# Moving the rotation tables of an S5 recurrence from VectorE to GpSimd

## The chip, the cores and the metric

The kernel runs on one core of a Trainium2 chip. The metric is the device time of one execution in microseconds (us). The core has five engines that take their instructions in order and meet only at semaphores: PE (TensorE, matmuls), DVE (VectorE), ACT (ScalarE), POOL (GpSimd) and SP (SyncE, which here issues most DMAs).

## The reference

One layer: two gated token mixers side by side, then a mixture of 32 experts, on 256 tokens of width 1024 in float32. The part that matters here is the S5 mixer, a complex linear recurrence over time for 32 groups of 64 states:

```python
a_bar = jnp.exp(lam * dt)
bu = lax.complex(jnp.einsum("gnh,blgh->blgn", b_bar.real, uf), jnp.einsum("gnh,blgh->blgn", b_bar.imag, uf))
_, states = lax.associative_scan(_ssm_combine, (a_seq, bu), axis=1)   # s_t = a_bar * s_{t-1} + bu_t
y = einsum(c_re, states.real) - einsum(c_im, states.imag) + d_skip * u
```

Beside it stands a causal convolution of width 3 over 1024 channels (`v = cg * xc`, three taps, times `bg`). Both mixers are gated and go through `w_o`; the result feeds a router and the experts, of which all weights are read (201 MB).

## The kernel before, in words

The 2048 states (32 groups x 64) are 16 steps `t` of 128 partitions, with the 256 time steps along the free axis. A complex recurrence with a_bar = rho * exp(i*theta) is computed as two real ones: the input is turned back by exp(-i*theta*t), two real scans with the factor rho run over time, and the result is turned forward again. The table of cosines and sines that this takes, `rot`, is made for four steps at once by `rotations(b)`, b = 0 to 3, from two tables of 16 powers each: `lowT` (powers 0 to 15 of exp(i*theta)) and `highT` (powers of its 16th), multiplied out to 16 x 16 = 256 time steps. Those are six operations on 128 x 1024 elements (L812 to L817). `rot` has two halves, used in turn; `rtmp` is scratch in x_region.

The order is written out by hand. `mixer_schedule` lays out a list that PE, ACT and DVE all follow: 48 `main(g)` and 18 `s5(t)`, where s5(t) stands behind main(4 + 2t). On PE, a main(g) is one projection of eight matmuls. g = 0 to 23 are three projections for each of the eight convolution tiles j (conv x, B, C), g = 24 to 31 the output projection of the convolution (it reads z_sb, what `conv(j)` on DVE leaves), g = 32 to 47 the gates. s5(t) on PE makes the inputs bu of steps t and t+1 at even t (L1152), and at odd t reads the finished states of steps t-3 and t-2 (L1167).

On DVE, behind the setup of the recurrence and its powers (L775 to L803) come CT (L824), rotations(0), then by the schedule `conv(j)` at g = 3j + 2 and `s5_step(t)`. conv(j) is L834 (one operand in PSUM), L835, L837, L838 (all in SBUF) and L839 (one operand in PSUM), which signals z_ready. s5_step(t) is L851 and L852 (bu in PSUM times cosines and sines; they signal bu_used, which PE waits for before it writes that bank again), L855, L856, two scans L858 and L859, and L864, L865, which signal q_ready. At every fourth step, t = 4, 8 and 12, rotations(b) runs first.

On POOL, `state_sums(t)` waits for q_ready and finishes the turned states with two operations on 128 x 256 (L485, L486), which signal s_ready. DVE waits in step t for s_ready of step t-2 before L864; PE waits for s_ready before L1167.

PE writes conv tile j into the banks of tile j-2 and so waits for z_ready of it; main(24) needs all eight tiles, the last, conv(7), for its eighth matmul. Weights of the mixers and the experts pass through a ring of eight slots, which SP refills as PE counts units_used and expert_units; the first expert loads also wait for the last L1167.

Of the kernel before, what the change touches and what calls it, by code (L numbers as in the profile page):

```python
# [15 lines left out]
P = 128  # L16
# [3 lines left out]
YB = SSM // P  # L20
# [56 lines left out]
def block_kernel(nc, x_in, norm_mix, w_in, conv_w, conv_b, w_conv_out, a_re, a_im, log_dt, b_re, b_im,  # L77
# [5 lines left out]
    ALU = mybir.AluOpType  # L83
# [5 lines left out]
    with ctx:  # L89
# [3 lines left out]
        def sem(name):  # L93
            return ctx.enter_context(nc.semaphore(name))
# [12 lines left out]
        par = sb("par", [P, 2])  # L107
# [32 lines left out]
        rtmp = x_region(0, 4, T)  # L140
# [43 lines left out]
        lowT = s5_region(3072, 2, ST, 16)  # L184
        highT = s5_region(3584, 2, ST, 16)
        extra1 = s5_region(0, UNIT)
        rot_region = region("rot_region", UNIT)
        rot = rot_region(0, 2, 2, 4, T)
# [20 lines left out]
        dve_step = sem("dve_step")  # L209
# [18 lines left out]
        bt_psum = sem("bt_psum")  # L228
        bt_ready = sem("bt_ready")
        ct_ready = sem("ct_ready")  # L230
        rot_ready = sem("rot_ready")
        bu_psum = sem("bu_psum")
        bu_used = sem("bu_used")
        q_ready = sem("q_ready")
# [207 lines left out]
        def _(pool):  # L442
            steps = [0]
# [34 lines left out]
            pool.wait_ge(expo_ready, 1)  # L478
            nc.gpsimd.tensor_tensor(s5c[:, 2, :], eul[:], s5c[:, 1, :], ALU.pow).then_inc(rho_ready, 1)

            def state_sums(t):

                s, sp = s_sb[:, t % 4], sprod[:, t % 2]
                pool.wait_ge(q_ready, t + 1)
                nc.gpsimd.tensor_tensor(s[:, 0, :], s[:, 0, :], sp[:, 1, :], ALU.subtract)  # L485
                nc.gpsimd.tensor_tensor(s[:, 1, :], s[:, 1, :], sp[:, 0, :], ALU.add).then_inc(s_ready, 1)  # L486

            for t in range(ST):
                state_sums(t)

            def route_weights():

                pool.wait_ge(exp_ready, 2)
# [184 lines left out]
        def _(dve):  # L678
            steps = [0]

            def link(ins):

                steps[0] += 1
                ins.then_inc(dve_step, 1)
                dve.wait_ge(dve_step, steps[0])

            V = nc.vector
# [75 lines left out]
            for g in range(2):  # L763
                h = slice(64 * g, 64 * g + 64)
# [8 lines left out]
            for tbl, first in ((lowT, None), (highT, lowT)):  # L773
# [11 lines left out]
                while n < 16:  # L785

                    if n > 1:
                        r, i = power(0, n // 2, tbl), power(1, n // 2, tbl)
# [13 lines left out]
                        link(V.tensor_tensor(t1, lo_i, pr, ALU.mult))  # L802
                        link(V.tensor_tensor(tbl[:, 1, :, n + 1:2 * n], t0, t1, ALU.add))  # L803
                    n *= 2

            def rotations(b):

                lo = [lowT[:, i, 4 * b:4 * b + 4, :].unsqueeze(2).to_broadcast([P, 4, 16, 16]) for i in range(2)]
                hi = [highT[:, i, 4 * b:4 * b + 4, :].unsqueeze(3).to_broadcast([P, 4, 16, 16]) for i in range(2)]
                o = [rot[:, b % 2, i].rearrange("p t (h l) -> p t h l", l=16) for i in range(2)]  # L810
                tmp = rtmp.rearrange("p t (h l) -> p t h l", l=16)
                V.tensor_tensor(o[0], lo[0], hi[0], ALU.mult)  # L812
                link(V.tensor_tensor(tmp, lo[1], hi[1], ALU.mult))
                link(V.tensor_tensor(o[0], o[0], tmp, ALU.subtract))
                V.tensor_tensor(o[1], lo[0], hi[1], ALU.mult)
                link(V.tensor_tensor(tmp, lo[1], hi[0], ALU.mult))
                V.tensor_tensor(o[1], o[1], tmp, ALU.add).then_inc(rot_ready, 1)  # L817
                dve.wait_ge(rot_ready, b + 1)

            dve.wait_ge(dve_step, steps[0])  # L820

            dve.wait_ge(bt_psum, 2)
            for i, (src, scale) in enumerate(((6, 1.0), (7, -1.0))):
                ins = V.tensor_scalar(CT[:, i], bank[src][:].rearrange("p (b n) -> p b n", b=YB), scale, None, ALU.mult)  # L824
            ins.then_inc(ct_ready, 1)
            rotations(0)

            def conv(j):

# [12 lines left out]
            def s5_step(t):  # L842

                b, q = t // 4, t % 4
                cos, sin = rot[:, b % 2, 0, q, :], rot[:, b % 2, 1, q, :]
                if q == 0 and b:
                    rotations(b)
                dve.wait_ge(bu_psum, t + 1)
                bu = bank[4 + t % 2][:].rearrange("p (i t) -> p i t", i=2)
                cos2, sin2 = (w.unsqueeze(1).to_broadcast([P, 2, T]) for w in (cos, sin))  # L850
                V.tensor_tensor(turned[:, 0], bu, cos2, ALU.mult)  # L851
                V.tensor_tensor(turned[:, 1], bu, sin2, ALU.mult).then_inc(bu_used, 1)  # L852
                dve.wait_ge(bu_used, t + 1)
                zin, zst = turned[:, 0], turned[:, 1]
                V.tensor_tensor(zin[:, 0, :], turned[:, 0, 0, :], turned[:, 1, 1, :], ALU.add)  # L855
                link(V.tensor_tensor(zin[:, 1, :], turned[:, 0, 1, :], turned[:, 1, 0, :], ALU.subtract))  # L856
                rho = s5c[:, 2, t:t + 1].to_broadcast([P, T])
                V.tensor_tensor_scan(zst[:, 0, :], rho, zin[:, 0, :], 0.0, ALU.mult, ALU.add)  # L858
                link(V.tensor_tensor_scan(zst[:, 1, :], rho, zin[:, 1, :], 0.0, ALU.mult, ALU.add))  # L859
                if t >= 2:  # L860
                    dve.wait_ge(s_ready, t - 1)
                if t >= 4:
                    dve.wait_ge(q_used, t - t % 2 - 2)
                V.tensor_tensor(s_sb[:, t % 4], zst, cos2, ALU.mult)  # L864
                ins = V.tensor_tensor(sprod[:, t % 2], zst, sin2, ALU.mult)  # L865
                ins.then_inc(q_ready, 1)
                dve.wait_ge(q_ready, t + 1)

            def y_pre(b):

# [498 lines left out]
```

## Time and profile before

| | us |
|---|---|
| median of 3 runs (762.48 to 763.97) | 763.11 |
| the profiled execution | 763.11 |
| its span on the core | 761.2 |
| PE busy | 616.8 (81%) |
| DVE busy | 203.1 (27%) |
| POOL busy | 42.7 (6%) |

The span runs from the first to the last instruction in the profile. Busy shares are means over stages that differ: DVE is busy nine tenths of the time up to about 165 us and hardly at all later; from about 310 us on the DMA engines are busy throughout, at 409 GB/s.

### The profile page before, as it was taken

What the parts mean: (1) busy time and instruction counts of PE and PEld (TensorE: products, weight loads), DVE (VectorE), ACT (ScalarE), POOL (GpSimd) and SP (SyncE); (2) the same over time, 40 slices, a digit from 0 to 9 for tenths busy, and PEclk for the clock granted to TensorE, in tenths of its full rate; (3) what the DMA queues carried; (4) which work ended last, traced back from release to release, by engine and by line L of the source; (5) the groups of instructions that cost most, each with busy time, mean ns of one, the idle gap of its engine ahead of it and who ended that gap; (6) DMA issues with size and microseconds to landing.
All of it is one profiled execution on the core that took longest, in us unless ns stands there. A gap on an engine that the chain in (4) does not pass through costs nothing.

```text
span 761.2 us, 8702 instructions
## 1 busy us (share of the span) xinstructions
PE 616.8 (81%) x3637; PEld 370.0 (49%) x3637; DVE 203.1 (27%) x434; ACT 80.0 (11%) x150; POOL 42.7 (6%) x68
## 2 busy tenths in 40 slices
PE   7999996999999989898955884884795595497573
PEld 7888885778887646253521430430341252143141
DVE  3898989865002144000000000010010000000002
ACT  3100100022210014100110000020000010000001
POOL 5002021211000011000000000000000000000000
PEclk9999999899999999999998998999898899899897
DMA  9984904441774545999999999999999999999991
GB/s 258 380 304 147 331 1 146 186 174 48 290 301 155 220 175 194 404 409 409 409 410 409 410 410 409 409 410 410 410 410 410 409 410 410 410 409 410 410 360 57
DMA packets 76423, 242.26 MB, mean 318 GB/s; under 512 B 9618, under 2 KB 9710, under 8 KB 76398
## 3 DMA queue, kind: packets, MB, share of 16 engines
q1 hardware_dynamic: 75534, 238.77, 80.7%
q10 hardware_dynamic: 864, 3.15, 1.3%
q8 instruction: 17, 0.28, 0.2%
q14 instruction: 8, 0.07, 0.0%
HBM read 240.86 MB, written 1.05 MB: 318 GB/s over the span
## 4 chain that ended last, share of the span: by engine, by line
PE 49%; DMA 37%; SPq 7%; DVE 4%; issue 2%; POOL 1%; ACT 1%; POOLq 0%; DVEq 0%
PE bank L1068 26%; DMA ring<-in_w_down 15%; DMA ring<-in_w_gate 12%; SPq L420 7%; DMA ring<-in_w_up 6%; PE bank L1301 6%; PE bank L1322 4%; PE bank L1180 3%; DMA rot_region<-in_w_down 3%; PE bank L1046 3%; PE bank L1334 1%; PE bank L1274 1%; PE bank L1152 1%; PE bank L1167 1%; PE bank L1228 1%
## 5 line engine op out<-in xcount | busy, mean ns | idle before, releaser
L1301 PE MATMUL bank<-ring,z_region 128*32 128x512 f32 x832 | 117.7, 700 | 87.3 <-DMA ring<-in_w_gate 50.2
L1068 PE MATMUL bank<-x_region,ring 128*128 128x256 f32 x688 | 152.3, 381 | 0.0
L1068 PEld LDWEIGHTS bank<-x_region,ring 128*128 128x128 f32 x688 | 129.6, 190 | 21.6 <-issue 4.0
L1301 PEld LDWEIGHTS bank<-ring,z_region 128*32 128x32 f32 x832 | 25.9, 117 | 175.7 <-DMA ring<-in_w_up 65.8
L1046 PEld LDWEIGHTS bank<-ident 128*128 128x128 f32 x496 | 61.9, 203 | 30.8 <-issue 26.4
L1046 PE MATMUL bank<-ident 128*128 128x128 f32 x496 | 67.2, 292 | 4.3 <-POOL ident L463 4.3
L1002 DVE TENSOR_TENSOR z_region<-z_region,bank 128x512 f32<-128x512 f32 x8 | 8.2, 1027 | 212.8 <-ACT z_region L650 212.8
L1322 PE MATMUL bank<-ring,m_region 128*32 128x512 f32 x320 | 47.8, 724 | 10.4 <-DMA ring<-in_w_down 9.1
L1006 DVE COPY m_region<-bank 128x512 f32<-128x512 f32 x8 | 5.5, 692 | 145.9 <-PE bank L1322 145.9
L1068 PE MATMUL bank<-z_region,ring 128*128 128x256 f32 x128 | 31.5, 405 | 6.3 <-DVE z_region L839 6.3
L1274 PEld LDWEIGHTS bank<-conv_region,h_region 128*128 128x128 f32 x256 | 31.0, 192 | 10.2 <-issue 10.1
L1274 PE MATMUL bank<-conv_region,h_region 128*128 128x128 f32 x256 | 33.4, 279 | 0.0
L1068 PEld LDWEIGHTS bank<-z_region,ring 128*128 128x128 f32 x128 | 25.5, 203 | 12.1 <-DVE z_region L839 6.7
L1334 PE MATMUL bank<-m_region,conv_region 128*128 128x512 f32 x64 | 29.4, 601 | 1.4 <-PE bank L1322 1.4
L1068 PE MATMUL bank<-y_region,ring 128*128 128x256 f32 x128 | 28.8, 380 | 0.6 <-issue 0.6
L1180 PE MATMUL bank<-ring,m_region 128*128 128x512 f32 x64 | 28.7, 593 | 0.3 <-PE bank L1068 0.3
L1068 PEld LDWEIGHTS bank<-y_region,ring 128*128 128x128 f32 x128 | 24.2, 190 | 6.8 <-issue 3.9
L650 ACT ACTIVATE z_region<-bank 128x512 f32<-128x512 f32 x8 | 4.8, 598 | 213.8 <-PE bank L1301 213.8
L515 POOL TENSOR_TENSOR stat<-stat,halfneg 128x1 f32<-128x1 f32 x2 | 1.1, 558 | 457.1 <-DVE stat L695 457.1
L1322 PEld LDWEIGHTS bank<-ring,m_region 128*32 128x32 f32 x320 | 10.3, 119 | 27.8 <-issue 13.7
L1334 PEld LDWEIGHTS bank<-m_region,conv_region 128*128 128x128 f32 x64 | 11.5, 189 | 19.9 <-issue 11.5
L899 DVE TENSOR_TENSOR conv_region<-bank,conv_region 128x256 f32<-128x256 f32 x8 | 3.4, 425 | 66.5 <-PE bank L1068 66.5
(229 smaller groups left out, 464.7 us busy)
## 6 DMA issues: line engine op xcount, KB each, us to landing
ring<-in_w_up SPq DMA_DIRECT2D x28, 2048.0 KB, 23.6
ring<-in_w_gate SPq DMA_DIRECT2D x24, 2048.0 KB, 23.5
ring<-in_w_down SPq DMA_DIRECT2D x20, 2048.0 KB, 23.6
ring<-in_w_in SPq DMA_DIRECT2D x11, 2048.0 KB, 12.9
x_region<-in_w_down SPq DMA_DIRECT2D x8, 2048.0 KB, 23.7
rot_region<-in_w_gate SPq DMA_DIRECT2D x4, 2048.0 KB, 23.2
s_region<-in_w_up SPq DMA_DIRECT2D x4, 2048.0 KB, 23.6
rot_region<-in_w_down SPq DMA_DIRECT2D x4, 2048.0 KB, 23.7
```

The source lines that it names most:

```text
L420: sp.dma_start(dst.rearrange("p (e n) -> p e n", e=PACK), src).then_inc(landed, 16)
L1002: V.tensor_tensor(act_sb.rearrange("p c q -> p q c"), silu.rearrange("p (q c) -> p q c", c=KF), bank[5][:].rearrange("p (q c) -> p q c", c ...
L1046: MM(bank[to][:, 0:P], ident[:], ident[:], start=True, stop=True)
L1068: ins = MM(dst, w[:, k, n * P:(n + 1) * P], rhs[:, k, :], start=k == 0, stop=k == kn - 1)
L1152: ins = MM(bank[4 + n][:, i * T:(i + 1) * T], BT[r, b, i, :], uT[r, b, :], start=True, stop=True)
L1167: ins = MM(bank[6 + b % 2][c, 0:T], CT[:, i, b, c], s_sb[:, (t + n) % 4, i, :], start=i == 0, stop=i == 1)
L1180: ins = MM(bank[4 + 2 * b + h][:], mixed[:, k, b * P:(b + 1) * P], w4(U_WO[k // 4])[:, k % 4, 512 * h:512 * h + 512], start=k == 0, stop=k ...
L1228: ins = MM(bank[2 * b + h][:], ident[:], x_sb[:, b, 512 * h:512 * h + 512], start=True, stop=True)
L1274: ins = MM(bank[GATHER_BANKS[part]][:, at:at + P], h2[:, b, k, :], sel[:, b].rearrange("p e s -> p (e s)"), start=b == 0, stop=b == TB - 1)
L1301: ins = MM(bank[4 + w % 2][q, :], xT[:, k, q], wt[:, e, 512 * kk:512 * kk + 512], start=k == 0, stop=k == KD - 1)
L1322: ins = MM(bank[6 + h][q, :], actT[:, c, q], wt[:, e, 512 * h:512 * h + 512], start=c == 0, stop=c == KF - 1)
L1334: MM(bank[2 * b + h][:], wselT[:, b, :], y_sb[:, 512 * h:512 * h + 512], start=False, stop=True, skip_group_check=True)
```

## The change

`rotations(b)` moves from DVE's program to POOL's. POOL makes rotations 0 and 1 before its first state_sums, and rotations 2 and 3 behind state_sums(3) and state_sums(7). Two semaphores come with it: DVE signals powers_ready when the tables of powers are done, and rot_used behind every fourth step, when half of `rot` may be written again. Each signal hangs on a copy of one element per partition. DVE waits for rot_ready at t = 0, 4, 8, 12. DVE's wait for its own last power (dve_step) ahead of L824 goes.

```diff
@@ block.gpsimd
+            pool.wait_ge(powers_ready, 1)
+
+            def rotations(b):
+                if b >= 2:
+                    pool.wait_ge(rot_used, b - 1)
...
+                nc.gpsimd.tensor_tensor(o[0], lo[0], hi[0], ALU.mult)
+                link(nc.gpsimd.tensor_tensor(tmp, lo[1], hi[1], ALU.mult))
+                link(nc.gpsimd.tensor_tensor(o[0], o[0], tmp, ALU.subtract))
+                nc.gpsimd.tensor_tensor(o[1], lo[0], hi[1], ALU.mult)
+                link(nc.gpsimd.tensor_tensor(tmp, lo[1], hi[0], ALU.mult))
+                nc.gpsimd.tensor_tensor(o[1], o[1], tmp, ALU.add).then_inc(rot_ready, 1)
+                pool.wait_ge(rot_ready, b + 1)
...
+            rotations(0)
+            rotations(1)
             for t in range(ST):
                 state_sums(t)
-
+                if t % 4 == 3 and t // 4 + 2 < YB:
+                    rotations(t // 4 + 2)
@@ block.vector
-            def rotations(b):
...
-            dve.wait_ge(dve_step, steps[0])
+            V.tensor_copy(par[:, 0:1], par[:, 1:2]).then_inc(powers_ready, 1)
...
-            rotations(0)
...
-                if q == 0 and b:
-                    rotations(b)
+                if q == 0:
+                    dve.wait_ge(rot_ready, b + 1)
...
+                if q == 3:
+                    V.tensor_copy(par[:, 0:1], par[:, 1:2]).then_inc(rot_used, 1)
+                    dve.wait_ge(rot_used, b + 1)
```

How the instructions stand, first on DVE from the end of the powers to the first step. Before, the two L824 are CT, L812 to L817 rotation 0, L834 to L839 conv(0), L851 the first of step 0:

```order
L824 TENSOR_SCALAR s_region<-bank 128x512
L812 TENSOR_TENSOR rot_region<-s_region 128x1024
L813 TENSOR_TENSOR x_region<-s_region 128x1024
L814 TENSOR_TENSOR rot_region<-rot_region,x_region 128x1024 [waits dve_step]
L815 TENSOR_TENSOR rot_region<-s_region 128x1024 [waits dve_step]
L816 TENSOR_TENSOR x_region<-s_region 128x1024
L817 TENSOR_TENSOR rot_region<-rot_region,x_region 128x1024 [waits dve_step]
L834 TENSOR_TENSOR conv_region<-bank,conv_region 128x256 [waits xbc_psum,xs_ready,rot_ready]
L835 TENSOR_SCALAR conv_region<-conv_region,cols 128x256 [waits dve_step]
```

Now, at the same place (the copy L827 signals powers_ready; L831 is CT, L840 to L845 conv(0), L857 the first of step 0):

```order
L827 COPY par<-par 128x1 [waits dve_step]
L831 TENSOR_SCALAR s_region<-bank 128x512 [waits bt_psum]
L831 TENSOR_SCALAR s_region<-bank 128x512
L840 TENSOR_TENSOR conv_region<-bank,conv_region 128x256 [waits xbc_psum,xs_ready]
L841 TENSOR_SCALAR conv_region<-conv_region,cols 128x256 [waits dve_step]
L843 SCALAR_TENSOR_TENSOR conv_region<-conv_region,cols 128x256 [waits dve_step]
L844 SCALAR_TENSOR_TENSOR conv_region<-conv_region,cols 128x256 [waits dve_step]
L845 TENSOR_TENSOR z_region<-bank,conv_region 128x256 [waits dve_step]
L857 TENSOR_TENSOR x_region<-bank,rot_region 128x512 [waits bu_psum,rot_ready,z_ready]
```

The six rotation operations are gone between CT and conv(0), and step 0 waits for rot_ready.

On POOL, behind the last operation of the setup (rho, L479), the sums of step 0 and 1 stood before:

```order
L479 TENSOR_TENSOR s5c<-eul,s5c 128x16 [waits expo_ready]
L485 TENSOR_TENSOR h_region<-h_region,s_region 128x256 [waits q_ready]
L486 TENSOR_TENSOR h_region<-h_region,s_region 128x256
L485 TENSOR_TENSOR h_region<-h_region,s_region 128x256 [waits q_ready]
L486 TENSOR_TENSOR h_region<-h_region,s_region 128x256
```

Now (L492 to L497 are a rotation, L504 and L505 the sums of a step; the first rotation has the same six rows and stands ahead of these):

```order
L492 TENSOR_TENSOR rot_region<-s_region 128x1024 [waits rot_ready]
L493 TENSOR_TENSOR x_region<-s_region 128x1024
L494 TENSOR_TENSOR rot_region<-rot_region,x_region 128x1024 [waits pool_step]
L495 TENSOR_TENSOR rot_region<-s_region 128x1024 [waits pool_step]
L496 TENSOR_TENSOR x_region<-s_region 128x1024
L497 TENSOR_TENSOR rot_region<-rot_region,x_region 128x1024 [waits pool_step]
L504 TENSOR_TENSOR h_region<-h_region,s_region 128x256 [waits q_ready,rot_ready]
L505 TENSOR_TENSOR h_region<-h_region,s_region 128x256
```

The sums of step 0 stand behind twelve operations of 128 x 1024 now, and those of steps 4 and 8 behind six more each.

## Rows read from the trace of the kernel before

**Rows 1.** The chain of waits in order of time: start us, us, what.
```profile
113.54 1.23 DVE rot_region L812
...
370.16 23.73 DMA ring<-in_w_up
```

**Rows 2.** Timeline of PE: start, us, engine, line, operation [idle before <-releaser].
```profile
62.16 1.13 PE L1152 MATMUL bank<-u_region,s_region 32*128 32x256 f32 x8
...
123.64 3.19 PE L1068 MATMUL bank<-z_region,ring 128*128 128x256 f32 x14
133.17 1.22 PE L1068 MATMUL bank<-z_region,ring 128*128 128x256 f32 x2 [6.34 <-DVE z_region L839]
134.32 2.07 PE L1152 MATMUL bank<-u_region,s_region 32*128 32x256 f32 x8
136.33 9.03 PE L1068 MATMUL bank<-z_region,ring 128*128 128x256 f32 x32
...
146.28 7.17 PE L1068 MATMUL bank<-z_region,ring 128*128 128x256 f32 x32
```

**Rows 3.** Busy us per stretch: PE, PEld, DVE, ACT, POOL; PEclk, DMA share, GB/s.
```profile
132.00:136.00 4.00, 2.83 (x10) 1.68 (x10) 1.05 (x3) 0.38 (x1) 0.00 (x0) 0.50 1.05 386
...
140.00:144.00 4.00, 4.00 (x20) 3.53 (x19) 3.90 (x8) 0.69 (x2) 1.42 (x2) 0.99 0.51 205
...
240.00:250.00 10.00, 10.00 (x33) 5.95 (x32) 2.47 (x6) 0.38 (x1) 0.00 (x0) 1.00 0.01 2
```

**Rows 4.** Timeline of SP's queue: the first expert load.
```profile
194.31 0.40 SPq L420 DMA_DIRECT2D rot_region<-in_w_gate  x1
```

**Rows 5.** Timeline of DVE, last power, first rotation, first conv, first step.
```profile
37.33 0.27 DVE L803 TENSOR_TENSOR s_region<-ptmp 128x112 f32<-128x112 f32 x1
...
38.90 1.21 DVE L812 TENSOR_TENSOR rot_region<-s_region 128x1024 f32<-128x1024 f32 x1
...
46.20 0.42 DVE L834 TENSOR_TENSOR conv_region<-bank,conv_region 128x256 f32<-128x256 f32 x1
...
48.61 0.69 DVE L851 TENSOR_TENSOR x_region<-bank,rot_region 128x512 f32<-128x512 f32 x1
```

**Rows 6.** Timeline of DVE, the three idle times between 38 and 130 us.
```profile
62.36 0.42 DVE L834 TENSOR_TENSOR conv_region<-bank,conv_region 128x256 f32<-128x256 f32 x1 [1.48 <-PE bank L1068]
...
75.17 0.42 DVE L834 TENSOR_TENSOR conv_region<-bank,conv_region 128x256 f32<-128x256 f32 x1 [0.92 <-PE bank L1068]
...
111.14 0.42 DVE L834 TENSOR_TENSOR conv_region<-bank,conv_region 128x256 f32<-128x256 f32 x1 [1.32 <-PE bank L1068]
```

**Rows 7.** Timeline of POOL, operations of 512 and of 64 elements.
```profile
280.05 1.28 POOL L508 TENSOR_TENSOR h_region<-x_region,u_region 128x512 f32<-128x512 f32 x1 [94.58 <-DVE x_region L910]
...
297.93 0.29 POOL L500 TENSOR_TENSOR conv_region<-conv_region,rs 128x64 f32<-128x64 f32 x1
```

**Rows 8.** Timeline of all engines, 145.6 to 151.1 us, POOL's sums beside rotation 3.
```profile
146.42 1.22 DVE L812 TENSOR_TENSOR rot_region<-s_region 128x1024 f32<-128x1024 f32 x1
146.46 1.77 POOL L485 TENSOR_TENSOR h_region<-h_region,s_region 128x256 f32<-128x256 f32 x1 [3.73 <-DVE s_region L865]
147.56 1.75 DVE L813 TENSOR_TENSOR x_region<-s_region 128x1024 f32<-128x1024 f32 x1
148.19 1.70 POOL L486 TENSOR_TENSOR h_region<-h_region,s_region 128x256 f32<-128x256 f32 x1
```

**Rows 9.** Timeline of all engines, 53.3 to 55.8 us, POOL's sums beside conv(1).
```profile
53.37 0.42 DVE L834 TENSOR_TENSOR conv_region<-bank,conv_region 128x256 f32<-128x256 f32 x1
53.41 0.72 POOL L485 TENSOR_TENSOR h_region<-h_region,s_region 128x256 f32<-128x256 f32 x1 [37.72 <-DVE s_region L865]
...
54.09 0.78 POOL L486 TENSOR_TENSOR h_region<-h_region,s_region 128x256 f32<-128x256 f32 x1
54.32 0.83 DVE L837 SCALAR_TENSOR_TENSOR conv_region<-conv_region,cols 128x256 f32<-128x256 f32 x1
55.19 0.48 DVE L838 SCALAR_TENSOR_TENSOR conv_region<-conv_region,cols 128x256 f32<-128x256 f32 x1
```

More of the change, by code:

```diff
@@ L230, in block_kernel @@
         ct_ready = sem("ct_ready")
+        powers_ready = sem("powers_ready")
         rot_ready = sem("rot_ready")
+        rot_used = sem("rot_used")
         bu_psum = sem("bu_psum")
@@ L479, in _ @@
             nc.gpsimd.tensor_tensor(s5c[:, 2, :], eul[:], s5c[:, 1, :], ALU.pow).then_inc(rho_ready, 1)
+            pool.wait_ge(powers_ready, 1)
+            def rotations(b):
+                if b >= 2:
+                    pool.wait_ge(rot_used, b - 1)
+                lo = [lowT[:, i, 4 * b:4 * b + 4, :].unsqueeze(2).to_broadcast([P, 4, 16, 16]) for i in range(2)]
+                hi = [highT[:, i, 4 * b:4 * b + 4, :].unsqueeze(3).to_broadcast([P, 4, 16, 16]) for i in range(2)]
+                o = [rot[:, b % 2, i].rearrange("p t (h l) -> p t h l", l=16) for i in range(2)]
+                tmp = rtmp.rearrange("p t (h l) -> p t h l", l=16)
+                nc.gpsimd.tensor_tensor(o[0], lo[0], hi[0], ALU.mult)
[5 more added lines that the diff above has]
+                pool.wait_ge(rot_ready, b + 1)
             def state_sums(t):
@@ L804, in _ @@
                     n *= 2
-            def rotations(b):
[L808 to L818, printed above, removed]
-            dve.wait_ge(dve_step, steps[0])
+            V.tensor_copy(par[:, 0:1], par[:, 1:2]).then_inc(powers_ready, 1)
             dve.wait_ge(bt_psum, 2)
```

## The prediction, made before the changed kernel was run

> **What bounds the kernel now.** I read the chain of waits first. Until the expert stage it is almost all PE (TensorE); VectorE (DVE) stands in it in one stretch only, from the third rotation (113.54 us) to the last convolution [rows 1]. PE's own timeline says why: PE is busy without a gap until 126.83 us, then idles 6.34 us for z_region of L839, which is conv(7) on DVE, and the work behind the gap is slow [rows 2]. The stretches give the granted clock there as 0.50 and later 0.99, that is 1.2 GHz and then 2.4 GHz again, after the idle time [rows 3]. What it costs: 1.22 us for two matmuls that take 0.22 each, 2.07 for 1.13, 9.03 for 7.17 [rows 2], together 3.6 us. So DVE owes PE at most 6.3 + 3.6 = 9.9 us. Behind that PE runs through again.
>
> A shift of PE at 133 us reaches the end. The expert loads are issued as PE releases slots (the first at 194.31 [rows 4]); the DMA engines stand still at 240 to 250 us (share 0.01 [rows 3]), so there is no backlog of transfers that could absorb or hide it; the chain passes to DMA only at 370.16 us [rows 1], and those transfers were released by PE too. I count every microsecond of PE before 302 us as one microsecond of the end.
>
> **What leaves DVE.** A rotation is six 128x1024 operations, L812 to L817. The first runs from 38.90 us to the conv at 46.20 [rows 5]: 7.30 us. Three of them (0, 1, 2) lie ahead of conv(7), so 21.9 us leave the stretch of DVE that PE waits for. That is what speaks for the change. DVE had only 1.48 + 0.92 + 1.32 us of idle time in it [rows 6].
>
> **What POOL (GpSimd) pays for one.** POOL does 128x64 in 0.29 and 128x512 in 1.28 us [rows 7], 128x256 in 0.72 [rows 9]: 2.2 ns for each further element, in both steps, the first with a broadcast operand as the rotations have. The operation of 128x1024 is not in the trace. Estimate: 1.28 + 512 x 2.19 ns = 2.40 us. Bounds: above, four times the 256 row, 2.88; below, DVE's own 1.22 us [rows 8]. I take 2.40, since three sizes lie on the line. A rotation alone is then 6 x 2.40 = 14.4 us against 7.3. The Trainium skill (GPSIMD Engine Reference, section 3.1) has 4497 ns for a two-input operation on 2048 float32 elements. Half of it would be 2.25 us, and the sum below would come out 3.6 us lower; the trace's line would give 4.64 us at 2048.
>
> **The two engines do not run side by side.** In the one place where POOL's sums meet a rotation they alternate strictly [rows 8]. DVE's L812 ends at 147.64 us; POOL's L485, begun at 146.46, ends at 148.23, 0.59 later, and takes 1.77 us where it takes 0.72 elsewhere [rows 9]. L813 ends 1.08 after that, POOL's L486 0.58 after L813. So each holds the other off for its whole working part: on POOL 0.59 of 0.72 us, on DVE 1.08 of 1.22 for 1024 elements. The small operations of conv behave alike: L837 takes 0.83, where L838, an operation of the same form, takes 0.48, and ends 0.28 after L486 ends [rows 9]. Where DVE has one operand in PSUM there is no such effect: L834 takes 0.42 us beside L485 [rows 9], as it does with POOL idle [rows 5]; L851 and L852 have operands of that kind. In a step of the recurrence that leaves six blocked operations (L855, L856, both scans, L864, L865), in a conv three (L835, L837, L838). For the scans no row shows it; if they were exempt, the sum would be 4.7 us lower.
>
> One round of the alternation is thus POOL's 2.40 - 0.12 = 2.28 us plus DVE's 0.27 (256 elements) or 0.53 (512), and one DVE operation gets through for each POOL operation.
>
> **The sum,** as lateness of DVE against the trace of before.
> - Rotation 0 begins on POOL at 37.9, when the powers are done (37.33 + 0.27 [rows 5], the copy and the signal), with conv(0) beside it. 14.4 us and 0.3 for conv's operations: ready at 52.6. Step 0 began at 48.61 [rows 5]: +4.0.
> - Rotation 1 follows at once and meets step 0. Six rounds: 6 x 2.28 + 2 x 0.27 + 4 x 0.53 = 16.3 us, where the step took 4.76 (48.61 [rows 5] to 53.37 [rows 9]). Step 0 ends at 69.1: +15.7. PE arrives at its second L1152 at 62.2 [rows 2] and waits for bu_used until 73.2.
> - The idle time ahead of conv(2) and conv(3), 2.4 us, goes; new collisions with the sums (0.4) and PE, which is late and at half clock after its wait of 11 us (0.5 to 0.7), take part of it back: -1.3, so +14.4 at conv(3).
> - Rotation 2 follows the sums of step 3, beside conv(3) and step 4. These take 7.2 us alone. Now: 0.9 for L834 and L835; six parts of POOL with five of DVE between them, 6 x 2.28 + 4 x 0.27 + 0.53 = 15.3 (the operations with a PSUM operand run beside them); then 0.5 for L859's part and 1.3 for L864 and L865. That is 18.0 us, +10.8. The old rotation 1, behind conv(3), is gone: -7.3. +17.9.
> - The idle 1.32 us ahead of conv(6) go: -1.1. +16.8.
> - Rotation 3 meets conv(6) and step 8 in the same way, 0.3 us later in the conv, behind the sums of step 7: +11.1; the old rotation 2 is gone: -7.3. +20.6 at step 8, and the same at conv(7).
>
> POOL's order matters in this: the sums of step 0 stand behind rotation 1 (69 us, when step 0 is done anyway), and those of step 4 behind rotation 2. Step 6 needs them, not step 5, so that costs nothing more. The small copies (powers_ready, rot_used) are 0.15 us each and count for nothing. Old rotation 3 lay at 146 to 155 us [rows 8], where PE waited for nothing, so its removal gains nothing, while the new one moves into the stretch that binds. PE then idles some 10 us for conv(7) instead of 6.3 and pays the 3.6 us of clock once, as before. Everything behind follows by +20.6.
>
> The profiled execution took 763.11 us, of which 761.2 are its span, and that is also the median. **Forecast: 763.1 + 20.6 = 783.7 us.** Twenty-four POOL operations stand in the sum, so each 0.1 us of one is worth 2.4 us.
>
> **Rivals.**
> 1. *The engines overlap after all; faster.* Then 21.9 us leave DVE's stretch, DVE is done with conv(7) before PE asks, and PE gets back both the wait and the clock: 763.1 - 9.9 = 753.2 us. POOL would keep up: rotations 0 and 1 end at about 67, the sums of steps 0 and 1 by 70, about when PE's first L1167 reads them. For it: L834, untouched [rows 9]. Against it: L813, two SBUF operands, 1.75 instead of 1.22 us [rows 8]. The Trainium skill (Advanced Engine Details and Errata, VectorE Performance Modes) names only VectorE instructions in a two-port mode as blocked by GpSimd. By that only L835 would meet POOL here and the result would be this rival's; L813 is a tensor_tensor and is blocked, so the trace disagrees.
> 2. *POOL's price decides.* The sum crosses zero where an operation of 1024 elements takes some 1.5 us: 24 rounds x (2.40 - 1.52) = 21 us. At DVE's 1.22 us the result would be about 755. For it, only that a longer operation might lose less at its start; against it the line of three sizes [rows 7, 9].
> 3. *The broadcast of four-dimensional operands, or the length, costs POOL more.* At 2.88 us: 24 x 0.48 = 11.5 more, 795 to 796.
>
> **How the numbers follow.** The forecast and its neighbourhood 0.72 (777 with POOL at 2.1 us, 779 with free scans, up to 788 at 2.6); rival 3 0.12, a third of it beyond 798; rival 1 0.09; rival 2 0.07, of which 0.03 within 0.2%. Together the range of 773 to 798 holds about 0.8. 0.2% is 1.5 us, about what a measurement of this kernel can tell from no change. Faster by more: 0.13; within: 0.03; slower by more: 0.84.
>
> **What would show it.** In the timeline of DVE, operations with two SBUF operands of 2.5 to 3 us beside POOL's of about 2.7, and the same lines at 0.4 to 0.7 elsewhere; rotation 0 ending near 52.6, step 0 near 69; on PE a wait of about 11 us at the second L1152, one of 2 to 3 at the fourth, about 10 ahead of conv(7)'s matmul, now near 153.8; granted clock below 1 around 75 and 155; from there every row as before, 20.6 us later. Wrong: DVE rows at their old length beside POOL (rival 1); POOL rows that say another size for 1024 elements without a DVE wait in them (rivals 2 and 3); or PE late at 154 and the end not, which would mean that transfers had slack.

## The result, and the profile after

| | us |
|---|---|
| before, median of 4 runs (762.48 to 763.97) | 763.08 |
| changed, median of 4 runs (775.19 to 777.94) | 775.66 |
| ratio | 1.0168, 95% interval 1.015 to 1.0186 |
| forecast | 783.7 (773 to 798) |

The change makes the kernel 12.6 us slower. The forecast had the direction and the mechanism; its size was 8 us too large, nearly all of it in one term, the price of an operation on POOL.

The changed kernel's lines are numbered 9 or so higher on PE and 6 higher on DVE: L1077 is the projection, L1161 makes the inputs of the steps, L840 to L845 are conv, L857 to L871 a step, L492 to L497 a rotation on POOL. Timeline of PE in the changed kernel (start us, us, line, operation [idle before <-releaser]), which answers to [rows 2]:

```profile
68.92 2.08 PE L1161 MATMUL bank<-u_region,s_region 32*128 32x256 f32 x8 [6.58 <-DVE x_region L858]
70.93 8.66 PE L1077 MATMUL bank<-x_region,ring 128*128 128x256 f32 x32
...
105.53 1.13 PE L1161 MATMUL bank<-u_region,s_region 32*128 32x256 f32 x8 [1.59 <-DVE x_region L858]
...
145.88 1.22 PE L1077 MATMUL bank<-z_region,ring 128*128 128x256 f32 x2 [8.20 <-DVE z_region L845]
147.03 2.08 PE L1161 MATMUL bank<-u_region,s_region 32*128 32x256 f32 x8
...
238.29 7.14 PE L1077 MATMUL bank<-y_region,ring 128*128 128x256 f32 x32 [0.61 <-issue]
```

One wait has become three: 6.58, 1.59 and 8.20 us. The matmul that waits for conv(7) starts at 145.88, where it started at 133.17: 12.7 us late. From there nothing is added on PE: y_region's projection begins at 238.29, where the kernel before had it at 225.75, 12.5 us late, and the median is 12.6 us late. The spans of the two profiled executions differ by a little less, 11.8 us (773.0 and 761.2).

The stretches of the changed kernel (PE, PEld, DVE, ACT, POOL busy; PEclk, DMA share, GB/s) show the granted clock behind the first and the last of the waits, to be read beside [rows 3]:

```profile
68.00:72.00 4.00, 3.08 (x11) 2.07 (x12) 3.90 (x8) 0.00 (x0) 0.00 (x0) 0.50 0.00 0
...
144.00:148.00 4.00, 2.12 (x6) 1.34 (x8) 1.73 (x3) 0.38 (x1) 0.57 (x1) 0.50 1.07 393
```

0.50 is 1.2 GHz, in both. The first of the two slow stretches costs PE time, but not the kernel, because DVE is what conv(7) waits for. It is a close thing: ahead of conv(6), at 122.00 us, DVE stands still for 0.26 us because PE is not ready. So two chains run almost level there, DVE's own and that of PE's first wait with the low clock behind it; e3 and e9 show what the second does when the first gets shorter.

Timeline of POOL in the changed kernel, rotation 0 and the first operation of rotation 1:

```profile
37.48 1.92 POOL L492 TENSOR_TENSOR rot_region<-s_region 128x1024 f32<-128x1024 f32 x1 [22.24 <-DVE par L827]
...
41.37 2.35 POOL L494 TENSOR_TENSOR rot_region<-rot_region,x_region 128x1024 f32<-128x1024 f32 x1
...
47.93 2.35 POOL L497 TENSOR_TENSOR rot_region<-rot_region,x_region 128x1024 f32<-128x1024 f32 x1
50.36 1.93 POOL L492 TENSOR_TENSOR rot_region<-s_region 128x1024 f32<-128x1024 f32 x1
```

At 47.93 DVE stands still, so 2.35 us is the price of L497 by itself; at 37.48 it has only an operation with a PSUM operand and then waits, so 1.92 us is that of L492. The four products of a rotation, whose operands are broadcast from tables of 16, cost 1.92 us; the difference and the sum, on two plain operands, cost 2.35. The forecast had 2.40 for all six.

And what DVE does meanwhile, in the changed kernel, for step 0 beside rotation 1 (in [rows 5] and [rows 9] step 0 takes 4.76 us):

```profile
50.37 0.69 DVE L857 TENSOR_TENSOR x_region<-bank,rot_region 128x512 f32<-128x512 f32 x1 [3.84 <-POOL rot_region L497]
50.98 0.68 DVE L858 TENSOR_TENSOR x_region<-bank,rot_region 128x512 f32<-128x512 f32 x1
51.69 0.88 DVE L861 TENSOR_TENSOR x_region<-x_region 128x256 f32<-128x256 f32 x1
52.49 2.14 DVE L862 TENSOR_TENSOR x_region<-x_region 128x256 f32<-128x256 f32 x1
54.66 2.73 DVE L864 TENSOR_TENSOR_SCAN x_region<-s5c,x_region 128x256 f32<-128x256 f32 x1
57.31 2.35 DVE L865 TENSOR_TENSOR_SCAN x_region<-s5c,x_region 128x256 f32<-128x256 f32 x1
59.69 2.23 DVE L870 TENSOR_TENSOR h_region<-x_region,rot_region 128x512 f32<-128x512 f32 x1
61.85 2.83 DVE L871 TENSOR_TENSOR s_region<-x_region,rot_region 128x512 f32<-128x512 f32 x1
64.72 0.42 DVE L840 TENSOR_TENSOR conv_region<-bank,conv_region 128x256 f32<-128x256 f32 x1
```

L857 and L858, with one operand in PSUM, keep their 0.69 and 0.68 us. The six behind them, the scans among them, take 0.88 to 2.83 us where they take 0.42 to 0.69: one for each operation of POOL. Step 0 takes 14.35 us instead of 4.76.

### The profile page after: what moved, and what is told of

It reads as the page before. It is cut to its first block, busy times and chain, and to the rows that moved or that the text cites. A ratio compares the mean times of both kernels' runs of the same rounds, so it can differ in the third digit from the quotient of the medians.

```text
span 773.0 us, 8709 instructions
## 1 busy us (share of the span) xinstructions
PE 625.0 (81%) x3637; PEld 369.0 (48%) x3637; DVE 206.9 (27%) x415; ACT 79.9 (10%) x150; POOL 92.5 (12%) x92
## 4 chain that ended last, share of the span: by engine, by line
PE 41%; DMA 37%; DVE 12%; issue 3%; SPq 3%; POOL 2%; ACT 1%; POOLq 0%; DVEq 0%
PE bank L1077 16%; DMA ring<-in_w_up 15%; DMA ring<-in_w_gate 15%; PE bank L1310 7%; PE bank L1331 4%; PE bank L1189 3%; DMA ring<-in_w_down 3%; DMA rot_region<-in_w_down 3%; SPq L422 3%; PE bank L1055 3%; PE bank L1343 1%; DVE x_region L865 1%; PE bank L1283 1%; DVE x_region L862 1%; DVE conv_region L843 1%
## 5 line engine op out<-in xcount | busy, mean ns | idle before, releaser
L1310 PE MATMUL bank<-ring,z_region 128*32 128x512 f32 x832 | 124.7, 738 | 88.1 <-DMA ring<-in_w_up 54.7
L1077 PE MATMUL bank<-x_region,ring 128*128 128x256 f32 x688 | 154.1, 384 | 0.2 <-DMA ring<-in_w_in 0.2
L1077 PEld LDWEIGHTS bank<-x_region,ring 128*128 128x128 f32 x688 | 130.6, 192 | 22.8 <-issue 4.4
L1055 PEld LDWEIGHTS bank<-ident 128*128 128x128 f32 x496 | 60.3, 199 | 29.9 <-issue 25.5
L1055 PE MATMUL bank<-ident 128*128 128x128 f32 x496 | 65.6, 289 | 4.3 <-POOL ident L465 4.3
L1077 PE MATMUL bank<-z_region,ring 128*128 128x256 f32 x128 | 31.3, 403 | 8.2 <-DVE z_region L845 8.2
L1283 PEld LDWEIGHTS bank<-conv_region,h_region 128*128 128x128 f32 x256 | 31.0, 192 | 10.1 <-issue 10.1
L1077 PEld LDWEIGHTS bank<-z_region,ring 128*128 128x128 f32 x128 | 25.3, 202 | 13.9 <-DVE z_region L845 8.6
L1077 PE MATMUL bank<-y_region,ring 128*128 128x256 f32 x128 | 28.8, 380 | 0.6 <-issue 0.6
L1077 PEld LDWEIGHTS bank<-y_region,ring 128*128 128x128 f32 x128 | 24.2, 190 | 6.8 <-issue 3.9
L504 POOL TENSOR_TENSOR h_region<-h_region,s_region 128x256 f32<-128x256 f32 x16 | 11.6, 727 | 84.2 <-DVE s_region L871 84.2
```

The source lines that it names most:

```text
L1055: MM(bank[to][:, 0:P], ident[:], ident[:], start=True, stop=True)
L1077: ins = MM(dst, w[:, k, n * P:(n + 1) * P], rhs[:, k, :], start=k == 0, stop=k == kn - 1)
L1283: ins = MM(bank[GATHER_BANKS[part]][:, at:at + P], h2[:, b, k, :], sel[:, b].rearrange("p e s -> p (e s)"), start=b == 0, stop=b == TB - 1)
L1310: ins = MM(bank[4 + w % 2][q, :], xT[:, k, q], wt[:, e, 512 * kk:512 * kk + 512], start=k == 0, stop=k == KD - 1)
```

## The experiments

Ten kernels were run, each beside the kernel before on the same chip. The theory: POOL and DVE hold each other off for the whole working part of an operation when both read two operands in SBUF, and what this costs DVE ahead of conv(7) reaches the end. The rival: the engines run side by side, and the results of POOL are late because they queue on POOL. A third question was the price of one POOL operation.

**e1, spare reads on POOL, DVE's program as before** (but for the copy that signals powers_ready; ACT waits for the spare work before it first writes m_region).

```diff
+            def spare_work(last=False):
+                for _ in range(6):
+                    link(nc.gpsimd.tensor_tensor(spare_v, lowT_b, highT_b, ALU.mult))
...
+            pool.wait_ge(powers_ready, 1)
+            spare_work()
+            spare_work()
             for t in range(ST):
                 state_sums(t)
+                if t in (3, 7):
+                    spare_work(t == 7)
```

> The kernel before, DVE's program unchanged, rotations on DVE. POOL in addition does 24 spare multiplications of 128x1024 (the operands of a rotation's first operation, result into an unused part of m_region), twelve once the powers are done, six behind the sums of step 3, six behind those of step 7. Nobody reads the result. Theory (each engine holds the other off while it reads two SBUF operands): DVE gets one operation through per 1.9 us of POOL, and now has its own rotations besides; by the accounting of the prediction with 1.92 us for such an operation, conv(7) ends some 33 us later and the time is 763.1 + 33 = 796 us (790 to 801). Rival (the changed kernel is slower because POOL's results come late, in the order on POOL, not because the engines collide): DVE waits for nothing new but the sums, which have slack, so 763 us.

Measured: 797.61 us, ratio 1.0465 (1.0438 to 1.0492). Timeline of DVE in e1, its own rotation 0 (L831 to L836 there):

```profile
40.52 2.94 DVE L832 TENSOR_TENSOR x_region<-s_region 128x1024 f32<-128x1024 f32 x1
43.49 2.83 DVE L833 TENSOR_TENSOR rot_region<-rot_region,x_region 128x1024 f32<-128x1024 f32 x1
```

2.83 us is 1.08 of DVE's own work behind some 1.75 of POOL's. Nobody reads the spare results here, and the time is 35.3 us longer than that of the kernel before, run beside it (762.3). The rival is out: the engines themselves collide.

**e2, spare memsets on POOL.**

```diff
-                    link(nc.gpsimd.tensor_tensor(spare_v, lowT_b, highT_b, ALU.mult))
+                    link(nc.gpsimd.memset(spare, 0.0))
```

(against e1; spare has 2048 elements per partition)

> As e1, but the spare work on POOL is 24 memsets of 128x2048, about 1.8 us each by the slope of the memsets in the trace, which read nothing. Nobody reads the result. If what collides is the reading of SBUF operands, DVE's operations keep their length and the time is 763 us (762 to 764). If any POOL operation on SBUF holds DVE off, the time is that of e1, some 30 us more. If nothing collides at all, e1 and this are both 763 us.

Measured: 766.54 us, ratio 1.0064 (1.0048 to 1.0081), against 762.3 for the kernel before, run beside it. Twelve memsets take 22.36 us on POOL, about what twelve such reads take alone (23.0). Timeline of DVE in e2, beside them:

```profile
38.74 1.22 DVE L828 TENSOR_TENSOR rot_region<-s_region 128x1024 f32<-128x1024 f32 x1
...
75.09 2.57 DVE L852 TENSOR_SCALAR conv_region<-conv_region,cols 128x256 f32<-128x256 f32 x1
77.70 0.48 DVE L854 SCALAR_TENSOR_TENSOR conv_region<-conv_region,cols 128x256 f32<-128x256 f32 x1
78.22 0.48 DVE L855 SCALAR_TENSOR_TENSOR conv_region<-conv_region,cols 128x256 f32<-128x256 f32 x1
```

The operations with two SBUF operands keep their length beside a memset, 1.22 us in the rotation and 0.48 in the conv (from 75.71 on six memsets follow each other without a gap), so it is the reading on POOL that blocks them. But the time is not that of before: 763 us (762 to 764) was expected. L852, the tensor_scalar from SBUF to SBUF, is still held, here behind the second of POOL's sums and then behind a memset, 2.57 us instead of 0.41. In the three other convs that meet memsets it takes 0.59, 0.73 and 0.81. For this one operation POOL's writing is enough. The one long hold spreads to PE, which waits and then runs slowly; timeline of PE in e2:

```profile
95.47 1.13 PE L1169 MATMUL bank<-u_region,s_region 32*128 32x256 f32 x8 [1.27 <-DVE x_region L869]
96.53 8.86 PE L1085 MATMUL bank<-x_region,ring 128*128 128x256 f32 x32
```

8.86 us stands where the kernel before has 7.17; the granted clock is 0.68 from 96 to 100 us. DVE then waits 2.11 us for PE ahead of conv(6) (1.32 before), and PE's wait for conv(7) ends at 136.06 us.

**e3, only rotations 0 and 1 on POOL.**

```diff
-                if t % 4 == 3 and t // 4 + 2 < YB:
-                    rotations(t // 4 + 2)
...
-                if q == 0:
+                if q == 0 and b in (2, 3):
+                    rotations(b)
+                elif q == 0:
                     dve.wait_ge(rot_ready, b + 1)
```

(against the changed kernel; DVE's rotations(b) is back, word for word)

> The change for rotations 0 and 1 alone; 2 and 3 are back on DVE ahead of steps 8 and 12. Theory, with the durations that the changed kernel's trace has for POOL's operations: rotation 1 still meets step 0 (step 0 some 11 us late, of which old rotation 1 gives back 7.3), nothing is added at step 4 and 8, and rotation 2 stays in DVE's stretch: about 763.1 + 10.5 = 773.5 us. Rival (no collision): rotation 1 leaves DVE, PE's wait shrinks to nothing or little: 753 to 763 us.

Measured: 774.19 us, ratio 1.0148 (1.0131 to 1.0165); expected 773.5. Against the kernel before, run beside it (762.3), it is 11.9 us, where 10.5 were expected. Timeline of PE, then one row of DVE, in e3:

```profile
69.15 2.08 PE L1176 MATMUL bank<-u_region,s_region 32*128 32x256 f32 x8 [7.71 <-DVE x_region L873]
71.15 9.89 PE L1092 MATMUL bank<-x_region,ring 128*128 128x256 f32 x32
```

```profile
121.79 0.42 DVE L853 TENSOR_TENSOR conv_region<-bank,conv_region 128x256 f32<-128x256 f32 x1 [2.41 <-PE bank L1092]
```

PE's first wait is 7.71 us, and at the low clock behind it (0.50 from 68 to 76 us) these rows take 2.08 and 9.89 us for 1.13 and 7.17. Together that is 11.4 us, nearly the whole loss. From 85 us on it is DVE that waits for PE, and PE's wait for conv(7) is 6.35 us, as in the kernel before. So taking rotations 2 and 3 off POOL gave back little (11.9 against 12.6 us): DVE's chain got shorter, and PE's, which had been level with it, was the one that counted.

**e4, only rotation 3 on POOL.**

```diff
             for t in range(ST):
                 state_sums(t)
+                if t == 7:
+                    rotations(3)
...
-                if q == 0 and b:
+                if q == 0 and b in (1, 2):
                     rotations(b)
+                elif q == 0 and b:
+                    dve.wait_ge(rot_pool, 1)
```

> Rotation 3 alone on POOL, behind the sums of step 7, with scratch of its own in m_region; 0, 1 and 2 stay on DVE. Nothing leaves the stretch of DVE that PE waits for (old rotation 3 lay behind it), and the collision with step 8 or its neighbours is moved into it. Theory: 763.1 + 9.5 = 772.6 us, a PE wait of about 15 us ahead of the last matmul of main(24). Rival (POOL work beside DVE is free): 762.7 to 763.1 us.

Measured: 772.36 us, ratio 1.0138 (1.0121 to 1.0155). Timeline of PE in e4:

```profile
142.65 1.22 PE L1097 MATMUL bank<-z_region,ring 128*128 128x256 f32 x2 [16.16 <-DVE z_region L863]
```

A rotation that lay where nobody waited, moved into the stretch that binds, costs 10.1 us, and PE's wait for conv(7) is 16.16 us instead of 6.34. In this order POOL's rotation 3 meets DVE's own rotation 2, whose first three operations take 2.37, 2.94 and 3.26 us instead of 1.22, rather than step 8; the price is nearly that which was expected all the same (9.5).

**e9, rotation 1 on POOL behind the sums of step 0.**

```diff
             rotations(0)
-            rotations(1)
             for t in range(ST):
                 state_sums(t)
+                if t == 0:
+                    rotations(1)
```

> The changed kernel with one thing moved: rotation 1 on POOL stands behind the sums of step 0 instead of ahead of them, so step 0 runs alone on DVE and rotation 1 meets conv(1), step 1 and what follows. Theory (what costs is the collision, wherever it lies in the stretch up to conv(7)): the waits of PE change places (about 3 us at its first L1167, 7 at the fourth L1152, 5 ahead of conv(7)), the time does not: 775.7 us, within 2. Rival (what costs is the late step 0, since the sums and the inputs queue behind it): step 0 ends 11 us sooner and most of that reaches PE: 764 to 769 us.

Measured: 775.62 us, ratio 1.0187 (1.0165 to 1.0208). The changed kernel has 775.66. Timeline of PE in e9:

```profile
73.50 1.92 PE L1177 MATMUL bank<-h_region,s_region 128*32 128x256 f32 x8 [3.55 <-POOL h_region L505]
...
105.05 2.07 PE L1162 MATMUL bank<-u_region,s_region 32*128 32x256 f32 x8 [4.10 <-DVE x_region L859]
...
146.14 1.22 PE L1078 MATMUL bank<-z_region,ring 128*128 128x256 f32 x2 [6.32 <-DVE z_region L846]
```

Timeline of DVE in e9:

```profile
124.13 0.43 DVE L841 TENSOR_TENSOR conv_region<-bank,conv_region 128x256 f32<-128x256 f32 x1 [2.87 <-PE bank L1078]
```

The waits are others: 3.55, 4.10 and 6.32 us, where about 3, 7 and 5 were expected. The start of the last is the same within 0.3 us (146.14 and 145.88). The rival is out, since by it most of the time that step 0 gained would have had to come back (764 to 769 us). But that the two kernels agree so closely is in part luck: here DVE waits 2.87 us for PE ahead of conv(6), so it is PE's two early waits and the low clock behind each that set the time, and in the changed kernel it is DVE's chain. What both share is that POOL's work lies in the stretch.

**e10, plain operands for the spare reads.**

```diff
-                    link(nc.gpsimd.tensor_tensor(spare_v, lowT_b, highT_b, ALU.mult))
+                    link(nc.gpsimd.tensor_tensor(spare_v, spare_v, spare_in, ALU.mult))
```

(against e1)

> As e1, but the 24 spare multiplications on POOL read two plain operands of 128x1024 (in m_region) where e1 reads two broadcast ones of 16 elements a piece. By the trace of the changed kernel POOL takes 1.92 us for a broadcast and 2.35 for a plain one. Theory (the form of the operands sets the price, 0.43 us for each of 24): e1 and 24 x 0.43 = 10 us, 807.5 us (804 to 811). Rival (the 2.35 us in the rotations come from waiting for the result before, or from DVE, not from the form): the same as e1, 797 us.

Measured: 807.71 us, ratio 1.0599 (1.0576 to 1.0622), 10.1 us more than e1 for 24 operations: 0.42 us each (10.4 us when each is taken against the kernel before that ran beside it). Of the instructions that write m_region, in e10 and then in e1, the shortest was:

```profile
L495 POOL TENSOR_TENSOR m_region<-m_region x18: 2340/3202/3215, 38.0 to 111.3; 128x1024 f32<-128x1024 f32 x18
```

```profile
L496 POOL TENSOR_TENSOR m_region<-s_region x24: 1923/2134/2792, 37.6 to 145.6; 128x1024 f32<-128x1024 f32 x24
```

2340 against 1923 ns (min/median/max; some records are missing in the first). The spare operation of e10 is a multiplication like that of e1, so the difference is not one of the arithmetic. It also writes over one of its operands, as the plain ones of a rotation do; but L508 in [rows 7], plain and writing elsewhere, lies with its 1.28 us for 512 elements on the line from 0.72 for 256 to 2.34 for 1024 (1.26 there), so that is not what costs. The form of the operands sets the price of a POOL operation, and each tenth of a microsecond of it is worth 2.4 us at the end, as the prediction said.

**e5, two steps of the recurrence later; all rotations on DVE.**

```diff
-        if g >= 4 and g % 2 == 0 and step < ST + S5_LAG:
+        if g >= 4 and g % 2 == 0 and g not in (20, 22) and step < ST + S5_LAG:
```

> The kernel before, all rotations on DVE, only the schedule changed: main(20) and main(22) are not followed by a step of the recurrence, so steps 8 and 9 (and rotation 2 ahead of them) come on DVE behind conv(7) and all later steps stand four mains later. Theory (DVE owes PE 6.3 us of wait and 3.6 us of low clock, and nothing else in the mixer stage): 16.8 us of DVE work leave the stretch, the wait goes, PE gets back 9.6 us: 753.5 us (752.5 to 756). Rival: the first expert loads wait for the last L1167, which is now some 14 us later against PE's other work; if the transfers have no slack there, a part of the gain or all of it is lost: 756 to 763 us.

Measured: 754.59 us, ratio 0.9895 (0.9871 to 0.9919). This beats both kernels. Timeline of PE in e5:

```profile
102.63 17.53 PE L1068 MATMUL bank<-x_region,ring 128*128 128x256 f32 x80
120.00 3.62 PE L1068 MATMUL bank<-z_region,ring 128*128 128x256 f32 x16
123.55 1.13 PE L1152 MATMUL bank<-u_region,s_region 32*128 32x256 f32 x8
...
214.62 7.14 PE L1068 MATMUL bank<-y_region,ring 128*128 128x256 f32 x32 [0.61 <-issue]
```

main(24) (L1068 from z_region) has no wait before its last matmul, and PE reaches y_region at 214.62, 11.1 us before [rows 2]'s kernel did (1.2 of which it has from its start, 28.53 instead of 29.72 us). So the whole of what DVE owed PE was to be had, by moving work that nobody waits for out of the stretch, without touching an engine. What the time gained is a little less (8.6 us). In this trace the eight transposes and the matmuls of the router take 1.94 and 4.14 us, where the kernel before took 1.06 and 3.62: 1.4 us, with the granted clock at 0.83 from 270 to 280.

**e6, the changed kernel with the schedule of e5.** The edit is that of e5, in the changed kernel.

> The changed kernel with the schedule of e5. Theory: rotation 3 on POOL still follows the sums of step 7 and meets the convs 6 and 7 only, fewer operations of DVE; what stays is the late step 0 (PE waits 7 us and loses the clock) and the collision of rotation 2: about 763.1 + 3 = 766 us, 12 us over e5. Rival (no collision): the same as e5.

Measured: 769.39 us, ratio 1.0088 (1.006 to 1.0115). 14.8 us over e5. Two steps have left the stretch, but the collisions of POOL's rotations with DVE are still in it, and so are waits of PE of 7.09, 1.41 and 1.96 us. It is 3 us more than expected. The waits and the slow rows behind the first and the last of them (0.95 and 1.71, then 1.69 us) make 14.8. In its trace, the wait of 1.96 us is followed by a slow stretch, which the expectation did not have:

```profile
138.46 0.70 PE L1077 MATMUL bank<-z_region,ring 128*128 128x256 f32 x2 [1.96 <-DVE z_region L845]
139.09 1.13 PE L1161 MATMUL bank<-u_region,s_region 32*128 32x256 f32 x8
140.15 8.86 PE L1077 MATMUL bank<-z_region,ring 128*128 128x256 f32 x32
```

8.86 us for what takes 7.17: 1.7 us, with the granted clock at 0.57 from 140 to 144.

**e8, one step later.** The edit of e5 with `g != 22`.

> As e5, but only main(22) goes without a step, so step 9 alone comes behind conv(7); rotation 2 and step 8 stay ahead of it. Theory: 4.8 us leave DVE's stretch, a wait of 1.5 to 2.6 us stays, too short (by the theory) to lower the clock for long: 763.1 - 7 = 756 us (755 to 758.5). Rival (a late last L1167 costs the transfers their slack): less gain than that, but more than e5 has if e5 is worse than 756.

Measured: 759.36 us, ratio 0.9946 (0.9924 to 0.9967); expected 756. The wait, 2.78 us, is a little over the 1.5 to 2.6 that were forecast, and its price was not forecast:

```profile
128.44 0.70 PE L1068 MATMUL bank<-z_region,ring 128*128 128x256 f32 x2 [2.78 <-DVE z_region L839]
129.07 1.14 PE L1167 MATMUL bank<-h_region,s_region 128*32 128x256 f32 x8
130.14 8.73 PE L1068 MATMUL bank<-z_region,ring 128*128 128x256 f32 x32
```

8.73 instead of 7.17 us again, with the granted clock at 0.74 from 128 to 132 and 0.83 in the next 4 us. At y_region PE is 5.2 us early (220.52), where 7 were expected. The step to be blamed is the expectation's "too short to lower the clock for long". The other 1.4 us went between there and the first packs: the router's matmuls took 4.54 us where the kernel before took 3.62, and the eight transposes ahead of them 1.79 instead of 1.06, again at a lower granted clock (0.83 from 280 to 290, where the kernel before had 1.00). From the expert load at 298.86 (302.67 before) to the end of the span it is 459.7 us, against 458.5 before. The profiled execution is the longest of six that lie between 756.55 and 760.57 us.

**e7, matmuls in the wait.**

```diff
                     if arrives is not None:
+                        if k == kn - 1:
+                            keep_clock(1, 26)
                         pe.wait_ge(arrives, k + 1)
```

> The kernel before with 26 matmuls of 128x128 on the identity into a bank that is free there (bank 1), on PE ahead of its wait for conv(7): 26 x 0.22 = 5.8 us of the 6.3 us that it stands still. Nobody reads them. Theory (of the 9.9 us, 3.6 are the clock that falls in the wait): the granted clock stays at 2.4 GHz, and the time is 763.1 - 3.5 = 759.6 us. Rival (the clock falls for another reason, or the slow stretch is made good later): 763 us; if the matmuls run into the end of the wait, up to 764 us.

Measured: 756.91 us, ratio 0.9918 (0.9895 to 0.9941). Timeline of PE in e7:

```profile
126.53 5.97 PE L1046 MATMUL bank<-ident 128*128 128x128 f32 x52
133.05 0.70 PE L1070 MATMUL bank<-z_region,ring 128*128 128x256 f32 x2 [0.55 <-DVE z_region L839]
133.68 1.13 PE L1154 MATMUL bank<-u_region,s_region 32*128 32x256 f32 x8
134.74 7.17 PE L1070 MATMUL bank<-z_region,ring 128*128 128x256 f32 x32
...
222.31 7.14 PE L1070 MATMUL bank<-y_region,ring 128*128 128x256 f32 x32 [0.61 <-issue]
```

The rows count two instructions for each of these matmuls, so x52 is the 26. 1.13 and 7.17 us where [rows 2] have 2.07 and 9.03: the clock holds, and PE reaches y_region 3.4 us earlier, as expected. The median gained 6.3 us, and the interval (4.5 to 8.0 us) lies above the 3.5 that were expected. The mixer stage explains 3.4 of it. The profiled execution, 759.1 us against 763.11, gained 4.0. Of the 3.4 us, 1.7 are lost again at the router, whose matmuls take 5.30 us instead of 3.62; and from the expert load at 300.89 to its end it takes 456.1 us, 2.4 less than the kernel before. That stretch takes between 456.1 and 460.1 us in the traces of the kernel before, the changed one and e3 to e8, with no order by the edit. Why it does, and why the median gained more than the mixer stage, no run shows.

## Why the prediction was right, and where its size was off

**What bounds the kernel** was read rightly. e5 removes DVE's debt and gains 8.6 us of the 9.9; e7 removes only the clock's part and gains 3.4 us on PE for 3.6. One term of the 3.6 was a little too large: the two instructions at the end of the wait take 0.70 us at the full clock (e7), not 0.44, so the low clock costs 3.3; 0.1 of e7's 3.4 lies in its start. That a delay of PE before 302 us reaches the end one for one shows in the changed kernel: 12.7, 12.5 and 12.4 us late at conv(7), at y_region and at the expert load of 302.67 us, and 12.6 us in the median. It holds to within some 2 us only, as the stretch behind that load varies by that much from trace to trace (e7).

**What leaves DVE** (7.3 us a rotation, three of them in the stretch) was right, and so was that the new rotation 3 moves into the stretch while the old one gave nothing back: e4 has that by itself.

**What POOL pays** was the step that failed in size: "I take 2.40, since three sizes lie on the line". For the two plain operations it is 2.35; for the four broadcast ones 1.92. The line had been drawn through rows with plain operands of 256 and 512 elements and a half broadcast one of 64, where 0.29 us does not tell the forms apart. A rotation alone is 4 x 1.92 + 2 x 2.35 = 12.4 us, not 14.4. Put into the sum: 16 x 0.48 + 8 x 0.05 = 8.1 us less, 20.6 - 8.1 = 12.5. Measured 12.6. (One addition of the sum is off: 52.6 + 16.3 is 68.9 and not 69.1, so the 20.6 hold 0.2 us too much.) The figure of the Trainium skill for 2048 elements (GPSIMD Engine Reference, section 3.1), halved to an estimate of 2.25 us, lies nearer to the mean of the six (2.06 us) than the line did; for a plain operation, 2.34 us, it is a little low.

**The alternation** was right as a rule and in detail: one DVE operation for each of POOL's, for the scans too, which had been open (L864 2.73, L865 2.35 us), and none for operations with a PSUM operand. e1 and e10 confirm it with work whose results nobody reads, and e2 that a POOL operation that only writes does not do it to operations with two SBUF operands. Rival 1 would have given 753.2 us and is out. The Trainium skill (Advanced Engine Details and Errata, VectorE Performance Modes) says that GpSimd instructions and two-port VectorE instructions block each other; read as holding for those alone, as the prediction tried it, it would have given that rival's result, and the blocked tensor_tensor and scans (0.88 to 2.83 us in step 0) rule that reading out. That e2's L852 is such a two-port instruction would fit, but no run shows it: its 0.41 us is no shorter than the 0.42 of a tensor_tensor of the same size.

**The sum,** step by step, as lateness against the kernel before:

| | forecast | measured |
|---|---|---|
| step 0 begins (rotation 0 ready) | +4.0 | +1.8 (50.37) |
| step 0 ends | +15.7 | +11.3 (64.72) |
| conv(3) begins | +14.4 | +9.7 (84.82) |
| step 4 ends | +17.9 | +11.7 (101.32) |
| conv(6) begins | +16.8 | +10.9 (122.00) |
| step 8 ends | +20.6 | +12.7 (138.27) |
| the matmul behind conv(7) | +20.6 | +12.7 (145.88) |

Each rotation's term is 1.5 to 2.2 us smaller than forecast, as the price of POOL's operations has it; the signs and the order of the terms hold. That DVE's chain could be summed by itself was right for this kernel, but by a margin of 0.26 us, which the prediction did not weigh. In e3 it fails: by DVE's chain alone conv(6) would be some 2.4 us late there (an estimate, 9.7 less the 7.3 of the old rotation 1), and it is 10.7 late (121.79 against 111.14), since PE is. Timeline of DVE in the kernel before, the ends of steps 4 and 8:

```profile
89.64 0.42 DVE L834 TENSOR_TENSOR conv_region<-bank,conv_region 128x256 f32<-128x256 f32 x1
...
125.61 0.69 DVE L851 TENSOR_TENSOR x_region<-bank,rot_region 128x512 f32<-128x512 f32 x1
```

Timeline of DVE in the changed kernel, the rows for the middle ones and for the end of step 8:

```profile
84.82 0.42 DVE L840 TENSOR_TENSOR conv_region<-bank,conv_region 128x256 f32<-128x256 f32 x1
...
101.32 0.42 DVE L840 TENSOR_TENSOR conv_region<-bank,conv_region 128x256 f32<-128x256 f32 x1
...
122.00 0.43 DVE L840 TENSOR_TENSOR conv_region<-bank,conv_region 128x256 f32<-128x256 f32 x1 [0.26 <-PE bank L1077]
...
138.27 0.69 DVE L857 TENSOR_TENSOR x_region<-bank,rot_region 128x512 f32<-128x512 f32 x1
```

PE's waits were forecast as 11, 2 to 3 and 10 us and are 6.58, 1.59 and 8.20. Rival 2's point of decision (about 1.5 us for an operation on POOL) was not tried.

## What to carry to other kernels

Before moving work to an idle engine, look in the trace for the places where the two already meet, and count how many operations of each read what the other blocks: here one row of 1.75 us instead of 1.22 gave the mechanism and the direction, and the price of an operation the size. A sum along one engine's chain counts only while no other chain is longer: here the two were level to 0.26 us, and taking two of the four rotations off POOL again gave back almost nothing (e3). An engine that is idle nine tenths of the time can still be the wrong place, if its work lands in the stretch that binds; moving two steps that nobody waits for out of the stretch on the same engine gained 8.6 us, and the change lost 12.6. Price a new operation from rows of its own form, broadcast or plain, not from its size alone.

## What the runs showed of the hardware that was not expected

- POOL reads broadcast operands faster: 1.92 us for 128x1024 from two tables of 16 elements a piece, 2.34 from plain operands (e1, e10, changed kernel).
- A POOL memset, which reads nothing, leaves DVE's tensor_tensor and scalar_tensor_tensor alone (1.22 and 0.48 us), and holds up a tensor_scalar from SBUF to SBUF: 0.59, 0.73, 0.81 and 2.57 us instead of 0.41 (e2).
- The granted clock falls behind waits of 1.96 and of 2.78 us as well, and each cost 1.6 to 1.7 us (e6, e8); in the profile before, only one of 6.34 us had shown it.
- The length of a wait does not decide it by itself: the clock fell behind one of 1.27 us (e2: 0.68 from 96 to 100 us) and stayed at 1.00 behind one of 1.41 (e6) and of 1.59 (changed kernel). Ahead of the router PE has the same waits (0.7, 0.2 and 1.3 us) in the kernel before, with the clock at 1.00, and in e5, e7 and e8, where it was 0.83 in the ten microseconds around them and cost 1.4 to 1.7 us.
